# Expert picks beside attention: two attention stages by head group, paired rows from pick 80, GELU for four picks at a time

## The chip, the core and the metric

The kernel runs on one core of one Trainium2 chip. The metric is the device time of one execution, in microseconds (us), lower is better. The core has five engines, each with its own queue of instructions that it works through in order: PE (TensorE, matrix products; its weight loads are listed as PEld), DVE (VectorE), ACT (ScalarE), POOL (GpSimd) and SP (SyncE, which here only issues transfers). Engines wait for each other by semaphores. On-chip data lie in SBUF (128 partitions) and in PSUM, where PE writes.

## The reference, cut to what matters

One decoder layer on 1024 tokens of width 1024, all in float32. `rms`, `mla`, `dilated` and `memory_attention` stand for the full functions.

```python
proj = rms(x) @ w_in
mixed = concat(rms(mla(proj)), rms(dilated(proj)))     # 8 heads and 8 heads, 64 values each, causal
h = x + mixed @ w_out
h = h + memory_attention(rms(h), rms(mem))
xn = rms(h)
for each chunk of 128 tokens:                           # 8 heads, 16 experts each: 128 picks a token
    expert, g = product_key_top_k(xn @ w_q, sub_keys)
    a = gelu(einsum('cd,chkd->chk', xn, u_tab[expert]))
    h += einsum('chk,chkd->cd', g * a, v_tab[expert])
out = rms(h)
```

`u_tab` and `v_tab` have 16384 rows of 4 KB each. A token has 128 picks; a pick of a chunk takes one row of `u_tab` and one of `v_tab` for each of its 128 tokens, so 512 KB and 512 KB from device memory. There are 8 chunks, 1024 picks and 1.07 GB of rows in all.

## The kernel before

**Chunks.** The tokens are 8 chunks of 128, one token in each partition. Chunks 0 to 2 are projected and attended first, alone. From then on the picks run as one long stream, and all other work is woven into it.

**The stream.** The list `ROWS` fixes the order of the half picks: ("u", g) is the gather and dot product of pick g, ("v", g) the gather and weighted sum. With `PAIRS_FROM = 331`, the first 22 rows are u; then u and v alternate with v 22 picks behind; from row 662 (`PAIRS_AT`) row 2g is u of pick g and row 2g+1 its v, and one gather of 8 KB per token from `peer_uv` brings both into two neighbouring slots. Before that row, each half pick is its own gather of 4 KB per token from `peer_u` or `peer_v`. Landed rows lie in `ring`, 8 slots of 4 KB per partition, and in the last stage also in `e_more_slots`, 4 more. POOL issues a gather (L278) as soon as the slots' last users are done.

**What one pick costs the engines.** DVE multiplies the u row by x and sums it (L394, into `s_dots`). GELU and the product with the gate give the coefficient: below pick 320 (`ALONE_FROM`) for 16 picks at a time, on ACT (L296) and DVE (L382); from pick 320 on pick by pick on ACT (`coeff_alone`, L341 and L343). The v row is added by two engines, each for its own columns: ACT makes a diagonal matrix of the coefficient (L324, 3 buffers), PE multiplies it with the first columns of the row into a PSUM accumulator (L503), and DVE adds the others to `s_h` (mode "split", L401) or to `e_part` (last stage, L427).

**The stages.** `STAGES` says for each stretch of rows which work lies beside it and how many columns PE takes: to row 150 the choice of experts for chunks 0 to 2 (1024 columns); to row 300 the projection of chunks 3 to 7 (none, DVE adds all 1024); to row 640 the attention of chunks 3 to 7 (512); to row 2048 the memory attention and choice of experts of chunks 3 to 7 (768). Each stage is a block of its own. At its end all engines meet; what it needs is then loaded by SP, and its SBUF is freed. POOL issues gathers for 8 rows beyond the end before it meets the others.

**Weaving.** Inside a stage each engine's program is written as: a piece of the stage's own work, then `stream.<engine>(row)`, which emits the engine's stream work up to that row. In `attend` a unit is one head of one chunk; the order is chunk by chunk, 16 units each, and a unit of chunk t covers t+1 blocks of 128 keys. The order within unit n is:

- PE: turn the probabilities of n (L1490), scores of n+2 (L1430, L1434), weigh the values of n (L1447), stream rows.
- ACT: copy the turned probabilities of n (L1313), stream rows, exponential of n+1 (L1290).
- DVE: shift and mask the scores of n+1 (L1342), stream rows.

The list `rows_until` gives a unit rows in proportion to its key blocks plus 3. The output projection of chunk t (16 products, 32 matmul records, L1465) is one long unit in chunk t+1, with 44 more shares of rows; that of chunk 7 comes last, without rows. SP loads 9 mask and bias tables per chunk. ACT holds one set of functions at a time: the exponential, GELU and the square root each need another, and the program shows an ACT_TABLE_LOAD where it changes.

## Time and profile before

| | us |
|---|---|
| median of 3 runs | 3798.14 |
| fastest and slowest of them | 3781.03, 3800.05 |
| span of the profiled execution (first to last instruction) | 3789.9 |
| engines busy: PE, DVE, POOL, ACT | 2933.6, 2484.4, 1420.4, 1298.0 |
| projection stage beside the stream, rows 150 to 300 | 926.6 to 1235.7 |
| attention stage beside the stream, rows 300 to 640 | 1235.7 to 1865.6 |
| last stage, rows 640 to 2048 | 1865.6 to 3789.9 |

The profile is one execution of its own, with a span of 3789.9 us; the median of the runs is 8.2 us above that span. Busy time of an engine is the sum of its instructions; PE's ends are modelled. The DMA share is the mean busy share of the 16 DMA engines. Stage borders were read from SP's first transfers of each stage.

### The profile page before, as it was taken

Reading aid. Unit: us, or ns where it says so; the run is one execution under the profiler, and the core shown is the slowest. Engines: PE = TensorE matmul, PEld = TensorE weight load, DVE = VectorE, ACT = ScalarE, POOL = GpSimd, SP = SyncE. Lnnn points to the kernel's source line nnn. Section 1 sums busy time; section 2 is a strip of 40 time slices with the busy share of each in tenths; the row PEclk is TensorE's granted clock in tenths of the full one; section 3 lists DMA queues with packets and bytes.
Section 4 is the critical chain, followed back from the end, with each engine's and each line's share of the span. In section 5 each row is a group of like instructions: output and inputs, shape, how many; then the busy total and the mean of one; then the engine's idle time right before and its main releaser. Section 6 shows DMA issues by size and latency. Waiting matters only on the chain.

```text
span 3789.9 us, 34958 instructions
## 1 busy us (share of the span) xinstructions
PE 2933.6 (77%) x8920; PEld 1517.5 (40%) x8920; DVE 2484.4 (66%) x5699; ACT 1298.0 (34%) x3333; POOL 1420.4 (37%) x1367
## 2 busy tenths in 40 slices
PE   8797866984886598989689797787878777766665
PEld 6655533431443355555344343333333333322222
DVE  0321218786876477767437888877887887788765
ACT  1212312221121244444234544444443454344333
POOL 0000003443776376657423333333333333333332
PEclk9897888997898799999899999999989999999999
DMA  7844156777998999999889999999999999999998
GB/s 298 274 147 184 57 215 214 238 263 283 346 338 327 352 369 341 363 352 355 333 318 369 401 411 417 409 414 415 411 407 421 413 405 407 421 410 414 417 411 351
DMA packets 274454, 1297.10 MB, mean 342 GB/s; under 512 B 27888, under 2 KB 63088, under 8 KB 180464
## 3 DMA queue, kind: packets, MB, share of 16 engines
q0 software_dynamic: 195120, 1073.83, 72.2%
q1 hardware_dynamic: 74384, 203.74, 14.4%
q10 hardware_dynamic: 4752, 17.30, 1.2%
q8 instruction: 74, 1.21, 0.1%
q14 instruction: 124, 1.02, 0.1%
HBM read 1231.07 MB, written 63.70 MB: 342 GB/s over the span
## 4 chain that ended last, share of the span: by engine, by line
DMA 31%; issue 7%; DVE 5%; PE 4%; ACT 3%; POOL 0%; POOLq 0%; DVEq 0%; SPq 0%; ACTq 0%
DMA s_ring<-peer_uv,s_expert 17%; DMA e_more_slots<-peer_uv,s_expert 10%; PE e_acc L503 3%; DVE e_part L427 1%; PE e_product L1859 1%; DMA e_more_slots<-peer_v,s_expert 1%; DMA next_h<-e_h 1%; DMA e_h<-norm_ffn_row 1%; DMA s_scratch<-norm_final_row 1%; DVE s_ring L394 1%; ACT L341 1%; ACT s_diagonal L324 0%; ACT s_gate L343 0%; DVE s_dots L394 0%; DVE e_more_slots L394 0%
## 5 line engine op out<-in xcount | busy, mean ns | idle before, releaser
L503 PE MATMUL e_acc<-s_ring,s_diagonal 128*128 128x512 f32 (+1 forms) x2168 | 898.8, 543 | 379.6 <-ACT s_diagonal L324 352.8
L394 DVE CUSTOM_DVE_ANT_0 s_ring<-s_ring,e_x_copy 128x1024 f32<-128x1024 f32 x548 | 666.6, 1217 | 221.9 <-DMA s_ring<-peer_uv,s_expert 215.1
L503 PEld LDWEIGHTS e_acc<-s_ring,s_diagonal 128*128 128x128 f32 x2168 | 396.5, 199 | 943.5 <-ACT s_diagonal L324 587.5
L278 POOL DMA_INDIRECT s_ring<-peer_uv,s_expert x462 | 437.5, 947 | 783.1 <-DVE e_part L427 551.8
L278 POOL DMA_INDIRECT s_ring<-peer_u,s_expert x331 | 377.4, 1140 | 449.9 <-DVE s_expert L1796 230.8
L503 PE MATMUL e_acc<-e_more_slots,s_diagonal 128*128 128x512 f32 (+1 forms) x948 | 387.4, 536 | 153.9 <-ACT s_diagonal L324 146.3
L278 POOL DMA_INDIRECT s_ring<-peer_v,s_expert x325 | 373.2, 1148 | 332.0 <-PE e_acc L503 94.9
L341 ACT ACTIVATE s_dots<-s_dots 128x1 f32<-128x1 f32 x704 | 142.2, 202 | 961.3 <-DVE s_dots L394 959.0
L324 ACT ACTIVATE s_diagonal<-s_ident,s_gate 128x128 f32<-128x128 f32 x949 | 371.2, 399 | 223.0 <-PE e_acc L503 100.1
L278 POOL DMA_INDIRECT e_more_slots<-peer_uv,s_expert x231 | 217.6, 942 | 413.8 <-DVE e_part L427 273.5
L394 DVE CUSTOM_DVE_ANT_0 s_ring<-s_ring,s_x 128x1024 f32<-128x1024 f32 x245 | 299.5, 1222 | 104.6 <-DMA s_ring<-peer_u,s_expert 69.2
L394 DVE CUSTOM_DVE_ANT_0 e_more_slots<-e_more_slots,e_x_copy 128x1024 f32<-128x1024 f32 x231 | 281.4, 1218 | 108.0 <-DMA e_more_slots<-peer_uv,s_expert 104.9
L503 PEld LDWEIGHTS e_acc<-e_more_slots,s_diagonal 128*128 128x128 f32 x948 | 174.2, 201 | 403.1 <-ACT s_diagonal L324 259.7
L401 DVE SCALAR_TENSOR_TENSOR s_h<-s_ring,s_gate,s_h 128x512 f32<-128x512 f32 (+1 forms) x245 | 224.0, 914 | 76.4 <-DMA s_ring<-peer_v,s_expert 55.3
L1859 PE MATMUL e_product<-e_peer_scores,e_rows 128*128 128x512 f32 x512 | 249.6, 600 | 1.1 <-ACT e_rows L1632 1.1
L427 DVE SCALAR_TENSOR_TENSOR e_part<-s_ring,s_gate,e_part 128x256 f32<-128x256 f32 x474 | 226.9, 479 | 17.6 <-issue 8.4
L503 PE MATMUL a_acc<-s_ring,s_diagonal 128*128 128x512 f32 x340 | 187.7, 654 | 54.9 <-DMA s_ring<-peer_v,s_expert 30.1
L343 ACT ACTIVATE s_gate<-s_dots,s_gate 128x1 f32<-128x1 f32 x704 | 207.2, 294 | 22.9
L1313 ACT ACTIVATE a_probs_t<-a_turned 128x128 f32<-128x128 f32 (+7 forms) x128 | 83.3, 651 | 322.0 <-PE a_turned L1490 270.8
L1447 PE MATMUL a_heads_out<-values_rest,a_probs_t 128*128 128x64 f32 x960 | 127.5, 285 | 23.0 <-ACT a_probs_t L1313 9.3
L1342 DVE CUSTOM_DVE_ANT_0 a_probs<-a_scores,a_tables 128x128 f32<-128x128 f32 (+7 forms) x128 | 96.1, 753 | 72.3 <-PE a_scores L1430 42.5
L1447 PEld LDWEIGHTS a_heads_out<-values_rest,a_probs_t 128*128 128x128 f32 x960 | 120.2, 199 | 57.2 <-issue 28.1
(233 smaller groups left out, 3618.5 us busy)
## 6 DMA issues: line engine op xcount, KB each, us to landing
w_in_kept<-w_in SPq DMA_DIRECT2D x8, 1104.0 KB, 11.8
w_in_gained<-w_in_kept SPq DMA_DIRECT2D x8, 1104.0 KB, 10.2
p_w_in<-w_in_gained SPq DMA_DIRECT2D x8, 1104.0 KB, 19.0
f_w_big<-w_mem_kv SPq DMA_DIRECT2D x4, 2048.0 KB, 19.2
f_w_big<-peer_w_q_t SPq DMA_DIRECT2D x2, 4096.0 KB, 17.9
peer_scores<-f_stage_s SPq DMA_DIRECT2D x16, 512.0 KB, 8.5
e_mem_scores<-mem_scores SPq DMA_DIRECT2D x2, 4096.0 KB, 14.6
e_mem_values<-mem_values SPq DMA_DIRECT2D x2, 4096.0 KB, 25.0
```

What stands on the lines that cost most here:

```text
L278: pool.indirect_dma_start(out=to, out_offset=None, in_=table, in_offset=bass.IndirectOffsetOnAxis(ap=self.expert[c % PICK_BUFFERS][:, k:k ...
L324: act.activation(self.diagonal[:, made % DIAGONALS, :], self.ident[:, :], ACT.Copy, scale=self.coeff(g)).then_inc(self.diagonal_ready, 1)
L341: act.activation(self.active[:, k:k + 1], self.dots[:, k:k + 1], ACT.Gelu).then_inc(self.activated_alone, 1)
L343: act.activation(self.coeff(g), self.active[:, k:k + 1], ACT.Copy, scale=self.coeff(g)).then_inc(self.coeff_made, 1)
L394: dve.tensor_tensor_reduce(row, row, x[:, :], 1.0, 0.0, ALU.mult, ALU.add, self.dots[:, k:k + 1]).then_inc(self.u_used, 1)
L401: dve.scalar_tensor_tensor(self.h[:, rest], row[:, rest], self.coeff(g), self.h[:, rest], ALU.mult, ALU.add).then_inc(self.v_dve, 1)
L427: dve.scalar_tensor_tensor(part, row, self.coeff(g), part, ALU.mult, ALU.add).then_inc(self.v_dve, 1)
L503: last = pe.matmul(self.acc[:, at:to], self.diagonal[:, made % DIAGONALS, :], row[:, at:to], start=(n == group[0]), stop=(n == group[-1]))
L1313: act.activation(probs_t[:, u % 2, 0:P * nb], turned[:, 0:P * nb], ACT.Copy).then_inc(p_t_ready, 1)
L1342: dve.tensor_tensor_reduce(probs[:, u % 2, 0:nk], scores[u % 2][:, 0:nk], tables[:, i % SLOTS, 0:nk], -scale, 3e38, ALU.add, ALU.min, neg_ ...
L1447: last = pe.matmul(heads_out[:, HEAD * h:HEAD * (h + 1)], probs_t[:, u % 2, P * k:P * (k + 1)], keep["values"][:, k, HEAD * u:HEAD * (u + ...
L1859: made = pe.matmul(bank, b.rows[:, P * k:P * (k + 1)], table_of(number)[:, k, :], start=(k == 0), stop=(k == DT - 1))
```

## The change

Five things change together.

1. `PAIRS_FROM` goes from 331 to 80, and `ALONE_FROM` with it from 320 to 80. Gathers are paired from row 160 (was 662). Rows 138 to 159 are 22 v rows, and row 2g is u of pick g from there.
2. Each stage has its own number of further slots beside the ring: 6 in the projection, 10 in the first attention stage, 8 in the second, 4 in the last (was 0, 0, 4). PE takes 384 columns in the attention stages (was 512), DVE 640.
3. In the attention stages ACT makes coefficients for 4 picks at a time (`make_coeffs`): one GELU of 4 columns, 4 copies with the gate, 4 diagonals; DVE's additions lie 4 to 8 rows behind. In the projection stage it works pick by pick, and ACT's stream calls there are more.
4. The attention is split in two blocks, `attend_group` 0 (MLA, rows 304 to 448) and 1 (dilated, rows 448 to 640). A unit is still a head of a chunk, in the order head by head with the 5 chunks of a head together. All q of the group stay in SBUF; keys are loaded by head; one table serves all MLA units, and one each head of the dilated ones (9 loads of 512 KB, was 45 loads of 256 to 512 KB).
5. The 5 output projections come after the last unit of group 1, with 16 shares of rows each. The projection stage ends at row 304 (was 300).

```diff
-PAIRS_FROM = 331
+PAIRS_FROM = 80
+BATCH = 4
...
-            if n == wide_from:
-                free = list(range(RING, WIDE_RING)) + free
+            if n == start:
+                free = [slot for slot in free if slot < RING]
+            if n == start + RING:
+                free = list(range(RING, RING + self.extra[s])) + free
+                last_in = {slot: m for slot, m in last_in.items() if slot < RING}
...
+    def picks_due(self, n):
+
+        g = ROWS[n][1]
+        if not self.batched[self.stage_of[n]]:
+            return [g]
+        return list(range(g + 1 - BATCH, g + 1)) if g % BATCH == BATCH - 1 else []
...
-            if kind == "v" and self.pe_columns(n) > 0:
+            if kind == "v":
+                due = self.picks_due(n)
                 if g >= ALONE_FROM:
-                    self.coeff_alone(g)
+                    if due:
+                        self.make_coeffs(due)
...
+                for d in due if self.pe_columns(n) > 0 else []:
+                    made = self.pe_through[V_AT[d]]
+                    need(act, self.v_pe, made - DIAGONALS)
...
+    def make_coeffs(self, picks):
...
+        act.wait_ge(self.u_used, picks[-1] + 1)
+        act.activation(self.active[:, k:k + many], self.dots[:, k:k + many], ACT.Gelu).then_inc(self.activated_alone, many)
+        act.wait_ge(self.activated_alone, made + many)
+        for g in picks:
+            at = g % PICKS
+            act.activation(self.coeff(g), self.active[:, at:at + 1], ACT.Copy, scale=self.coeff(g)).then_inc(self.coeff_made, 1)
+        act.wait_ge(self.coeff_made, made + many)
...
+        if self.batched[self.stage_of[n]]:
+            behind = {0: [n - 8, n - 6], 1: [n - 6, n - 4]}.get(g % BATCH, [])
+            last = [n - 6, n - 4, n - 2, n]
+        else:
+            behind = [n - 2]
+            last = [n]
...
                 if more:
                     square_x(t + 1)
+                if woven:
+                    beside(stream.scalar, t, 3)
+                if more:
                     keep_x_t(t + 1)
...
+def attend_group(nc, io, group, first, end, mixed, stream, until):
...
+        UNITS = [(h, t, first + t + 1) for h in range(HEADS) for t in range(COUNT)]
...
+        weights = np.array([nb + 3 for _, _, nb in UNITS] + ([FINISH_WEIGHT] * COUNT if group == 1 else []))
...
+            for n, (h, t, nb) in enumerate(UNITS):
+                act.wait_ge(p_turned, n + 1)
+                act.activation(probs_t[:, n % 2, 0:P * nb], turned[:, 0:P * nb], ACT.Copy).then_inc(p_t_ready, 1)
+                stream.scalar(rows_until[n])
+                if n < LAST:
+                    softmax(n + 1)
...
+            if group == 1:
+                pe.wait_ge(w_loaded, 16)
+                turn_mixed(0)
+                for t in range(COUNT):
+                    project(t, (rows_until[LAST + t], rows_until[LAST + 1 + t]))
+                    if t + 1 < COUNT:
+                        turn_mixed(t + 1)
...
-PICK_FIRST, PROJECT_REST, ATTEND_REST = 150, 300, 640
-STAGES = [(PICK_FIRST, "pe", D), (PROJECT_REST, "split", 0), (ATTEND_REST, "split", BANK), (len(ROWS), "pe", 3 * D // 4)]
+PICK_FIRST, PROJECT_REST, ATTEND_MLA, ATTEND_REST = 150, 304, 448, 640
+STAGES = [Stage(PICK_FIRST, "pe", D), Stage(PROJECT_REST, "split", 0, 6), Stage(ATTEND_MLA, "split", 3 * P, 10, True),
+          Stage(ATTEND_REST, "split", 3 * P, 8, True), Stage(len(ROWS), "pe", 3 * D // 4, 4)]
```

**ACT's queue in the attention stage.** `a_probs` is the exponential, `a_probs_t` the copy of the turned probabilities, `s_dots` GELU, `s_diagonal` a diagonal. Before, in chunk 6 (896 keys):

```order
L1313 ACTIVATE a_probs_t<-a_turned 128x896
L324 ACTIVATE s_diagonal<-s_ident,s_gate 128x128 x2
L1290 ACTIVATE a_probs,a_sums<-a_probs,a_neg_max 128x896
L1313 ACTIVATE a_probs_t<-a_turned 128x896
L296 ACT_TABLE_LOAD
L296 ACTIVATE s_dots<-s_dots 128x16
L324 ACTIVATE s_diagonal<-s_ident,s_gate 128x128 x10
L1290 ACT_TABLE_LOAD
```

Now, late in the MLA stage (`s_gate` is the copy that makes a coefficient):

```order
L1647 ACTIVATE g_probs_t_g<-g_turned_g 128x640
L1624 ACTIVATE g_probs_g,g_sums_g<-g_probs_g,g_neg_max_g 128x768
L1647 ACTIVATE g_probs_t_g<-g_turned_g 128x768
L373 ACT_TABLE_LOAD
L373 ACTIVATE s_dots<-s_dots 128x4
L377 ACTIVATE s_gate<-s_dots,s_gate 128x1 x4
L355 ACTIVATE s_diagonal<-s_ident,s_gate 128x128 x4
L1624 ACT_TABLE_LOAD
L1624 ACTIVATE g_probs_g,g_sums_g<-g_probs_g,g_neg_max_g 128x896
```

The diagonals of one or two picks in every unit become those of four picks in every second or third unit, and GELU, its table load and the one for the next exponential come with each such group; before they came once in 16 picks.

**PE's queue in the attention stage.** `a_acc` is the stream's product, the rest is attention. Before:

```order
L1490 MATMUL a_turned<-s_ident,a_probs 128x128 x6
L1430 MATMUL a_scores_3<-mla_k_t_rest,a_q_mla 128x512
L1430 MATMUL a_scores_3<-mla_k_t_rest,a_q_mla 128x256
L1447 MATMUL a_heads_out<-values_rest,a_probs_t 128x64 x6
L503 MATMUL a_acc<-s_ring,s_diagonal 128x512 x2
```

Now:

```order
L1792 MATMUL g_turned_g<-s_ident,g_probs_g 128x128 x5
L1749 MATMUL g_scores_g<-g_k_t_g,g_q_g 128x512
L1749 MATMUL g_scores_g<-g_k_t_g,g_q_g 128x384
L1761 MATMUL g_heads_out_g<-g_values_g,g_probs_t_g 128x64 x5
L1792 MATMUL g_turned_g<-s_ident,g_probs_g 128x128 x6
L1749 MATMUL g_scores_g<-g_k_t_g,g_q_g 128x512 x2
L1761 MATMUL g_heads_out_g<-g_values_g,g_probs_t_g 128x64 x6
L560 MATMUL g_acc_g<-s_ring,s_diagonal 128x384
L560 MATMUL g_acc_g<-g_more_slots_g,s_diagonal 128x384 x3
```

The stream's products, 512 wide and two in most units, are now 384 wide and four in a row, with one or two units between them that have none.

**ACT's queue in the projection stage.** `p_x_pair` is the square of the next chunk's x. Before:

```order
L948 ACTIVATE p_c_scaled,p_c_stat<-p_pair_b 128x256
L951 ACT_TABLE_LOAD
L951 ACTIVATE p_c_stat<-p_c_stat,p_eps 128x1
L952 ACTIVATE p_c_stat<-p_c_stat,p_eps 128x1
L956 ACTIVATE p_dqk<-p_pair_c 128x1024
L933 ACTIVATE p_x_pair,p_x_stat<-p_x_pair 128x1024
```

Now:

```order
L373 ACTIVATE s_dots<-s_dots 128x1
L377 ACTIVATE s_gate<-s_dots,s_gate 128x1
L1014 ACTIVATE p_dqk<-p_pair_c 128x1024
L991 ACTIVATE p_x_pair,p_x_stat<-p_x_pair 128x1024
L993 ACT_TABLE_LOAD
L993 ACTIVATE p_x_stat<-p_x_stat,p_eps 128x1
L373 ACT_TABLE_LOAD
L373 ACTIVATE s_dots<-s_dots 128x1
L377 ACTIVATE s_gate<-s_dots,s_gate 128x1
```

The square, and with it the root that DVE's scaling of the next chunk waits for, now stands behind GELUs, each of which waits for a dot product of DVE.

## Rows read from the trace of the kernel before

**Rows 1.** The page: span, and DMA share in tenths, in 40 equal slices
```profile
span 3789.9 us, 34958 instructions
...
DMA  7844156777998999999889999999999999999998
```

**Rows 2.** Stretches: us, busy us (count) by engine, PE clock, DMA share, GB/s
```profile
core 0: us, PE busy (x) PEld busy (x) DVE busy (x) ACT busy (x) POOL busy (x), PEclk, DMA share, GB/s
...
926.60:1235.70 309.10, 229.69 (x685) 126.75 (x685) 219.69 (x322) 52.70 (x91) 202.40 (x150) 0.86 0.92 337
1235.70:1300.00 64.30, 30.22 (x83) 15.60 (x84) 23.08 (x44) 11.94 (x27) 18.18 (x18) 0.63 1.00 361
...
1865.60:1990.00 124.40, 86.35 (x228) 44.98 (x229) 37.57 (x71) 39.35 (x106) 28.22 (x30) 0.83 0.88 344
1990.00:3780.00 1790.00, 1348.41 (x3393) 616.11 (x3391) 1409.44 (x3383) 759.64 (x2243) 640.18 (x678) 0.96 1.00 408
1235.70:1865.60 629.90, 540.75 (x2268) 316.99 (x2268) 421.61 (x731) 248.89 (x486) 386.29 (x340) 0.93 0.94 350
```

**Rows 3.** The page's groups, gathers on POOL: busy, mean ns, idle before, releasers
```profile
L278 POOL DMA_INDIRECT s_ring<-peer_uv,s_expert x462 | 437.5, 947 | 783.1 <-DVE e_part L427 551.8
L278 POOL DMA_INDIRECT s_ring<-peer_u,s_expert x331 | 377.4, 1140 | 449.9 <-DVE s_expert L1796 230.8
```

**Rows 4.** The chain that ended last, its last piece: start, us, what
```profile
3764.18 9.87 DMA s_ring<-peer_uv,s_expert
```

**Rows 5.** PE in time order, unit of chunk 5: start, us, what
```profile
1447.13 0.82 PE L1490 MATMUL a_turned<-s_ident,a_probs 128*128 128x128 f32 x6
...
1450.36 1.08 PE L503 MATMUL a_acc<-s_ring,s_diagonal 128*128 128x512 f32 x2
```

**Rows 6.** ACT in order of time, the same chunk, with a table load
```profile
1457.14 0.81 ACT L1313 ACTIVATE a_probs_t<-a_turned 128x768 f32<-128x768 f32 x1 [0.48 <-PE a_turned L1490]
1457.85 0.68 ACT L324 ACTIVATE s_diagonal<-s_ident,s_gate 128x128 f32<-128x128 f32 x2
1458.55 1.28 ACT L1290 ACT_TABLE_LOAD   x1
1459.84 0.94 ACT L1290 ACTIVATE a_probs<-a_probs,a_neg_max 128x768 f32<-128x768 f32 x1
```

**Rows 7.** Groups of the attention stage: busy us, mean ns, idle before
```profile
L394 DVE CUSTOM_DVE_ANT_0 s_ring<-s_ring,s_x 128x1024 f32<-128x1024 f32 x170 | 207.9, 1223 | 71.9 <-DMA s_ring<-peer_u,s_expert 61.9 <-issue 9.0 <-DMA s_x<-next_x 0.4
...
L503 PE MATMUL a_acc<-s_ring,s_diagonal 128*128 128x512 f32 x340 | 187.7, 654 | 54.9 <-DMA s_ring<-peer_v,s_expert 30.1 <-ACT s_diagonal L324 14.4 <-issue 10.2
L401 DVE SCALAR_TENSOR_TENSOR s_h<-s_ring,s_gate,s_h 128x512 f32<-128x512 f32 x170 | 127.7, 751 | 56.3 <-DMA s_ring<-peer_v,s_expert 43.5 <-DMA s_h<-next_h 5.4 <-issue 4.7
...
L1465 PE MATMUL a_turned<-a_w_out,a_mixed_t 128*128 128x512 f32 x160 | 76.1, 598 | 0.0
```

**Rows 8.** Whom DVE waited for in the attention stage: us, times, longest
```profile
DVE s_ring L394 <- DMA s_ring<-peer_u,s_expert: 61.9, 67, 4.6
DVE s_h L401 <- DMA s_ring<-peer_v,s_expert: 43.5, 42, 8.0
```

**Rows 9.** PE in time order, start of the attention stage
```profile
1255.87 3.75 PE L1430 MATMUL a_scores<-mla_k_t_rest,a_q_mla 96*128 96x512 f32 x4 [14.13 <-DMA a_q_mla<-mla_q_t]
...
1268.73 1.94 PE L1447 MATMUL a_heads_out<-values_rest,a_probs_t 128*128 128x64 f32 x8 [6.36 <-DMA values_rest<-kept_values]
```

**Rows 10.** The last stage's products, groups of the page, and the coefficient's copy
```profile
L503 PE MATMUL e_acc<-s_ring,s_diagonal 128*128 128x512 f32 (+1 forms) x2168 | 898.8, 543 | 379.6 <-ACT s_diagonal L324 352.8
...
L343 ACT ACTIVATE s_gate<-s_dots,s_gate 128x1 f32<-128x1 f32 x704 | 207.2, 294 | 22.9
```

**Rows 11.** Whom DVE waited for in the projection stage, its steady part
```profile
DVE s_h L401 <- DMA s_ring<-peer_v,s_expert: 11.5, 14, 2.8
...
DVE s_ring L394 <- DMA s_ring<-peer_u,s_expert: 6.7, 9, 1.3
```

**Rows 12.** A group of the projection stage on ACT
```profile
L956 ACT ACTIVATE p_dqk<-p_pair_c 128x1024 f32<-128x1024 f32 x5 | 5.1, 1024 | 55.4 <-PE p_pair_c L1091 45.3 <-DVE s_scratch L483 10.2
```

448 lines of the change are left out of this document (325 added, 123 removed).

## The prediction

> **What bounds the kernel now.** I read the page's slices first, then stretches by stage, then the order of instructions inside a stage. After the projection starts the transfers are busy nearly all the time [rows 1], but not at one rate: 350 GB/s in the attention stage at a share of 0.94, 408 GB/s in the last stage at 1.00 [rows 2]. Scaled to the same share that is 372 against 408. The first takes its rows in gathers of 4 KB per token, the second in gathers of 8 KB. The last stage is bound by transfers: its chain is a row of gathers of about 9.87 us each, several in flight [rows 4], while PE is busy 1348 and DVE 1409 of 1790 us [rows 2]. The change leaves its 1408 rows alone, so whatever is gained must come from the 309.1 us of projection and the 629.9 us of attention [rows 2].
>
> In the attention stage two limits lie close together. DVE waited 61.9 us for u rows and 43.5 us for v rows [rows 8], so transfers hold it back. PE is busy 541 of 630 us [rows 2], and in a unit of chunk 5 it works without a gap: its own work takes from 1447.13 to 1450.36, that is 3.23 us, and the stream's products follow at once [rows 5]. ACT has 249 us of work there [rows 2]. It is the engine that gets new work.
>
> **Transfers in the attention stages.** Before: 350 GB/s for 629.9 us is 220 MB [rows 2]. The change drops 13.0 MB of tables (45 loads of 256 to 512 KB, 17.7 MB, become 9 of 512 KB, 4.7 MB) and 4 half picks (2.1 MB). The remaining 205 MB take 503 us at the last stage's 408 GB/s [rows 2], and 550 us at the 372 that 4 KB gathers reach. I take 408, since the gathers are those of the last stage and the slots are 18 and 16 instead of 12. So transfers alone would allow the stages to shrink by 127 us. POOL has half the gathers to issue, 947 ns each instead of 1140 [rows 3]; it bounds neither.
>
> **The engines in the attention stages.** A unit with no stream work on PE takes its 3.23 us, 3.3 with a hand-over [rows 5]. A unit with a group of four picks goes by ACT, since the next exponential stands behind the whole group. Counted from the exponential that starts it, for 768 keys: PE's turning and a hand-over 0.75; the copy 0.71 until the next instruction starts [rows 6]; table load 1.28 [rows 6]; GELU 0.21, an estimate from the short instructions; four copies with the gate, 4 x 0.29 = 1.16 [rows 10]; four diagonals, the fourth waiting for the first product because there are three buffers, 1.6, an estimate from 0.68 for two [rows 6]; table load 1.28 and the exponential 0.94 [rows 6]. Sum 7.9, and 0.5 for DVE's last dot product of the group arriving late: 8.4 us. PE's own work in such a unit would be 3.3 and four products of 384 columns. One of 512 columns took 187.7 / 170 = 1.10 us [rows 7]; idle waits are in that, so I count 0.75 of 0.87, or 0.66. That is 5.9 us, so 2.5 us of PE idle per group is the price of batching with the table loads.
>
> There are 136 rows in the 40 MLA units, 17 groups, and 150 rows in the 40 dilated ones, 18.75 groups. With 35.75 group units and 44.25 others: 35.75 x 8.4 + 44.25 x 3.3 = 446 us. The five output projections now stand alone: 76.1 / 5 = 15.2 us each [rows 7], with turning, hand-overs and 3.4 picks about 19, so 95 us. The first eight rows of both stages take 10 us.
>
> **Starts and ends.** Before, the first scores came 20.2 us after the stage's start and the first weighing 33.0 us after it, behind 3 MB of keys and 4 MB of values [rows 9]; the 64 us there ran at a granted clock of 0.63 [rows 2]. Now the first scores wait for one head's keys, one q and one table, 1.3 MB, so I take 10 us for the MLA stage. The second stage costs a start that was not there, 10 us, and the end of the first (five squares of ACT at about 0.6, a root with its table load, five scalings of DVE, the barrier) 12 us. The last end is 6 us. Together 38 us; the bound is 25 if the loads land behind stream work, 60 if each start costs what it does now.
>
> Sum: 446 + 95 + 10 + 38 = 589 us of engines against 503 of transfers. Two limits this close with few slots between them do not overlap fully, and a batch holds four to six of its 8 or 9 pairs of slots; I add 16 us. **605 us against 629.9, so -25 us.** Bounds: 560 with full overlap and each group at 7.9 or less, 670 with groups at 10 us (35.75 x 1.6 = 57 more).
>
> [...] In the trace nothing stands around a table load: the diagonals end at 1458.53, the load starts at 1458.55 and ends at 1459.83, and the exponential starts at 1459.84 [rows 6]. [...]
>
> **The projection stage.** It is DVE's: 220 of 309 us busy [rows 2], with additions of all 1024 columns. Gone: its waits for rows, 11.5 and 6.7 us [rows 11], less what stays, so -16. New: ACT makes each coefficient and waits for DVE's dot products before its own work. In each of four chunks DVE's scaling of the next x waits for the copy and the square behind the last GELU, 1.02 us each [rows 12], a table load 1.28 [rows 6] and a root, 4.2 us, of which one addition covers 1.3: 4 x 3 = +12. In the same way DVE waits for the root of the compressed rows, 5 x 1.7 = +8. Seven more v rows and three fewer u rows on DVE at about 1.3 us each (a dot product is 1.22 [rows 7]): +5. Net about +9; I keep +6, since paired gathers also shorten the landing of a chunk's other loads. Bounds -20 and +25.
>
> **The first and the last stage.** Up to row 150 there are 6 more v and 6 fewer u; PE gets more and DVE less, and I count nothing (bounds -8 and +10). After row 640, the 22 v rows that opened the last stage are now 11 picks, so before row 705, while chunk 3's memory attention runs, PE has 11 products fewer: 4 records of 898.8 / 2168 = 0.41 us each [rows 10], 1.66 us, 18 us in all. PE is busy 86 of 124 us there and the transfer share 0.88 [rows 2]; a third of it shows, -6 (bounds -18 and +5, since DVE gets 11 dot products more).
>
> **Sum.** 3789.9 - 25 + 6 + 0 - 6 = 3765 us of span. The median of the runs is 8.2 us above the profiled span, so **3773 us**, 0.7% below 3798.14.
>
> **Rivals.**
>
> - *Lock step.* ACT's group waits for the fourth dot product, PE for ACT, the release of slots for PE, and the next gathers for the slots. If DVE or a gather is late in most groups, a group unit costs 10 us and not 8.4. For it: four to six pairs of 8 or 9 are held, so two or three gathers are in flight at times, where the last stage keeps about four [rows 4]. Against it: a group cycle is one group unit and about 1.2 others, 12.4 us, and DVE has 11 us of work in it: four dot products of 1.3 with their read-out, four additions of 640 columns at 0.9 (751 ns for 512 [rows 7]) and 2.2 shifts of about 0.9. It gives 35.75 x 1.6 = +57 and +15 more in the projection, so 3845 us. It decides from a group unit of 9.5 us on.
> - *Transfers were the only limit.* PE's 541 busy us [rows 2] are partly waits for rows, and ACT's group hides behind PE. Then attention takes 545 us: 3713. For it: 105 us of DVE's waits [rows 8]. Against it: PE works gaplessly in the unit shown [rows 5].
> - *Nothing moves.* The gain in transfers is spent on group units (9.1 us instead of 8.4, +25) and the time is that of now, 3798. For it: PE was the second limit all along.
> [...]
>
> **Chances.** Forecast 0.44, lock step 0.23, transfers only 0.14, nothing moves 0.17, table loads 0.02. A measurement of this kernel tells about 0.5%, 19 us, from no change. The forecast's own range is 3745 to 3800; a fifth of it lies within 19 us. So faster 0.44 x 0.8 + 0.14 = 0.49, same 0.09 + 0.17 = 0.26, slower 0.25. The range from 3708 to 3842 leaves out the better end of the second rival and the upper half of the first.
>
> **What would show it.** Right: the attention stages at 590 to 620 us together with a transfer share well under 0.94; DVE's waits for rows nearly gone; ACT with 83 table loads instead of 32 in them; PE waiting for the exponential behind a group for 2 to 3 us; the last stage at 408 GB/s and 1918 us. Wrong: a group unit of 10 us or more, or PE without idle in group units; a projection stage over 335 us; the last stage's rate changed.

## The result, and the profile after

The changed kernel took 3846.53 us, the median of four runs (3834.90 to 3847.70). The kernel before, on the same chip, took 3792.59 (3781.03 to 3800.05). The ratio is 1.0141, 95% interval 1.0116 to 1.0166: it is slower by 1.4%, where 0.7% faster was forecast. The time is 4.5 us above the upper end of the range and within 2 us of the rival called lock step (3845).

First the page of the changed kernel: its span, the granted clock and the transfer share in 40 slices (before: [rows 1]).

```profile
span 3845.7 us, 35059 instructions
...
PEclk9897878997998898789979999999999999999999
DMA  7844156778898987878599999999999999999998
```

Attention lies in slices 14 to 20. There the transfer share was 8 or 9 throughout; now it is 8, 7 or 5 from slice 15 on: rows no longer come as fast as they can. The stages follow, cut where SyncE issues the first transfer of each (columns as in [rows 2]): projection, both attention stages, the output projections within them, and the last stage.

```profile
933.60:1244.80 311.20, 228.28 (x685) 125.41 (x685) 222.91 (x319) 100.63 (x242) 121.01 (x78) 0.86 0.89 342
1244.80:1926.00 681.20, 536.75 (x2264) 336.51 (x2264) 437.79 (x729) 364.75 (x735) 202.48 (x168) 0.86 0.80 302
1816.80:1926.00 109.20, 93.38 (x264) 46.42 (x264) 50.90 (x79) 31.14 (x74) 23.06 (x19) 0.94 0.63 240
1926.00:3845.00 1919.00, 1411.19 (x3576) 649.08 (x3576) 1455.04 (x3466) 799.10 (x2342) 663.01 (x700) 0.95 0.99 404
```

The span grew by 55.8 us, from 3789.9 to 3845.7. Attention grew by 51.3 (681.2 after 629.9), the projection by 2.1 (311.2 after 309.1), all ahead of the projection by 7.0 (933.6 after 926.6), and the last stage shrank by 4.6 (from 1924.3 to 1919.7). The 7.0 us can't be put down to the change: in the experiments below, all of which share the code ahead of the projection with the changed kernel, the projection began anywhere from 922.1 to 938.8. So the question is attention. There the transfer share fell to 0.80 from 0.94, PE's busy time is as before (537 after 541 us) in a stage 51 us longer, and ACT's went from 249 to 365 us.

Next the waits of the MLA stage, from 1265 to 1505 us, of all engines: who waited for whom, us in total, times, longest.

```profile
ACT g_probs_t_g L1647 <- PE g_turned_g L1792: 70.6, 40, 16.7
...
DVE g_probs_g L1676 <- PE g_scores_g L1749: 33.0, 8, 16.7
...
PE g_acc_g L560 <- ACT s_diagonal L355: 23.9, 16, 4.0
...
PE g_scores_g L1749 <- DMA g_q_g<-mla_q_t: 14.9, 1, 14.9
...
ACT s_diagonal L355 <- PE g_acc_g L560: 11.3, 16, 1.2
...
ACT L373 <- DVE s_dots L428: 8.5, 6, 3.3
...
DVE s_ring L428 <- DMA s_ring<-peer_uv,s_expert: 0.7, 2, 0.4
```

DVE's waits for rows, 61.9 and 43.5 us before [rows 8], are 0.7 here and 8.4 in all of attention. In their place each of three engines waits for another: PE for ACT's diagonals 16 times, once in each group, ACT for PE 16 times at the fourth diagonal, DVE for PE's scores.

And one group unit in order of time (start, us, engine, what; in brackets the idle time before and who ended it). It answers to [rows 5, 6]. Here s_dots is the tile of dot products, g_turned_g the turned probabilities, g_acc_g the bank in which PE adds rows.

```profile
1390.19 0.19 ACT L1624 ACTIVATION_READ_ACCUMULATOR g_probs_g<-g_probs_g,g_neg_max_g 128x1 f32 x1
1390.43 0.76 PE L1792 MATMUL g_turned_g<-s_ident,g_probs_g 128*128 128x128 f32 x5 [0.20 <-ACT g_probs_g L1624]
...
1391.23 0.71 ACT L1647 ACTIVATE g_probs_t_g<-g_turned_g 128x640 f32<-128x640 f32 x1 [0.85 <-PE g_turned_g L1792]
...
1392.67 1.28 ACT L373 ACT_TABLE_LOAD   x1 [0.73 <-DVE s_dots L428]
...
1393.96 0.20 ACT L373 ACTIVATE s_dots<-s_dots 128x4 f32<-128x4 f32 x1
1394.20 0.85 ACT L377 ACTIVATE s_gate<-s_dots,s_gate 128x1 f32<-128x1 f32 x4
...
1395.09 0.99 ACT L355 ACTIVATE s_diagonal<-s_ident,s_gate 128x128 f32<-128x128 f32 x3
1395.54 4.32 PE L560 MATMUL g_acc_g<-s_ring,s_diagonal 128*128 128x384 f32 x8 [1.78 <-ACT s_diagonal L355]
...
1397.23 0.40 ACT L355 ACTIVATE s_diagonal<-s_ident,s_gate 128x128 f32<-128x128 f32 x1 [1.15 <-PE g_acc_g L560]
1397.65 1.28 ACT L1624 ACT_TABLE_LOAD   x1
...
1398.94 0.94 ACT L1624 ACTIVATE g_probs_g<-g_probs_g,g_neg_max_g 128x768 f32<-128x768 f32 x1
...
1400.03 0.44 PE L1792 MATMUL g_turned_g<-s_ident,g_probs_g 128*128 128x128 f32 x2 [0.16 <-ACT g_probs_g L1624]
```

From the end of one exponential to the end of the next it is 9.6 us. ACT stands idle only for the turning (0.85), DVE's fourth dot (0.73) and PE's first product (1.15). PE turns again 0.16 us after the exponential.

This unit is not the typical one. The next table adds up ACT's time by term over all 34 group units of attention (my sums from ACT's instructions in order of time).

| term of a group unit, us | forecast | this unit | mean of 34 |
|---|---|---|---|
| waiting for PE's turning | 0.75 | 0.85 | 1.82 |
| copy | 0.71 | 0.71 | 0.89 |
| waiting for DVE's fourth dot | 0.5 | 0.73 | 0.46 |
| two table loads | 2.56 | 2.58 | 2.59 |
| GELU, four copies with the gate | 1.37 | 1.13 | 1.13 |
| four diagonals with the wait for PE's first product | 1.6 | 2.56 | 2.32 |
| exponential with its read-out | 0.94 | 1.04 | 1.05 |
| sum | 8.4 | 9.6 | 10.2 |

The largest difference is the turning, which PE cannot begin before it has ended the work of the unit before. In a unit of the dilated stage ACT's exponential and its read-out ended at 1583.67, but PE was still weighing values, and ACT then waited 1.67 us:

```profile
1583.65 1.10 PE L1761 MATMUL g_heads_out_g<-g_values_g,g_probs_t_g 128*128 128x64 f32 x8
1584.59 0.72 PE L1792 MATMUL g_turned_g<-s_ident,g_probs_g 128*128 128x128 f32 x5
```

DVE's fourth dot was late in only 13 of the 34 units.

Taken the same way, from ACT's exponentials in order of time, all of attention splits as in this table (my grouping of the trace; "plain" units hold no GELU).

| part of attention | forecast | measured |
|---|---|---|
| group units | 35.75 x 8.4 = 300 | 34 x 10.2 = 347 |
| plain units | 44.25 x 3.3 = 146 | 44 x 3.05 = 134 |
| starts of both stages, with the first eight rows | 30 | 28.8 + 24.7 = 54 |
| ends of both | 12 + 6 = 18 | 18.9 for the first, with its last unit (the last end is in the row below) |
| five output projections | 95 | 109 |
| end of a chunk's sum inside attention | none | 19 |
| overlap that is not full | 16 | none |
| sum | 605 | 681 |

A start runs from the stage's first transfer to the end of its first exponential (13.7 and 15.5 us) and on to the second (15.0 and 9.2 beyond a plain unit, waits for the queries above all). The chunk's end is one unit of 21.6 us around 1652.

### The profile page after: what moved, and what is told of

Same layout as the page of the kernel before. It is cut to its first block and busy times, and to the rows that moved or that the text cites. A ratio compares the mean times of both kernels' runs of the same rounds, so it can differ in the third digit from the quotient of the medians.

```text
span 3845.7 us, 35059 instructions
## 1 busy us (share of the span) xinstructions
PE 2925.1 (76%) x8896; PEld 1534.4 (40%) x8896; DVE 2504.1 (65%) x5693; ACT 1463.4 (38%) x3730; POOL 1148.8 (30%) x1116
## 5 line engine op out<-in xcount | busy, mean ns | idle before, releaser
L306 POOL DMA_INDIRECT s_ring<-peer_uv,s_expert x590 | 615.0, 1042 | 1205.7 <-DVE e_part L482 607.5
L373 ACT ACTIVATE s_dots<-s_dots 128x1 f32<-128x1 f32 (+1 forms) x818 | 165.4, 202 | 1128.2 <-DVE s_dots L428 1126.7
L560 PE MATMUL e_acc<-e_more_slots,s_diagonal 128*128 128x256 f32 (+1 forms) x936 | 376.3, 528 | 157.7 <-ACT s_diagonal L355 151.1
L355 ACT ACTIVATE s_diagonal<-s_ident,s_gate 128x128 f32<-128x128 f32 x942 | 366.6, 399 | 165.3 <-PE e_acc L560 83.3
L377 ACT ACTIVATE s_gate<-s_dots,s_gate 128x1 f32<-128x1 f32 x944 | 264.4, 293 | 26.6
L464 DVE SCALAR_TENSOR_TENSOR s_h<-s_ring,s_gate,s_h 128x640 f32<-128x640 f32 (+1 forms) x128 | 132.2, 1032 | 53.5 <-DMA p_sin<-sin 26.2
L306 POOL DMA_INDIRECT s_ring<-peer_u,s_expert x80 | 78.0, 975 | 289.4 <-DVE s_expert L2089 238.3
L428 DVE CUSTOM_DVE_ANT_0 s_ring<-s_ring,s_x 128x1024 f32<-128x1024 f32 x120 | 145.4, 1220 | 12.3 <-DMA s_ring<-peer_uv,s_expert 5.9
L1749 PE MATMUL g_scores_g<-g_k_t_g,g_q_g 64*128 64x512 f32 (+7 forms) x288 | 129.7, 569 | 23.8 <-DMA g_q_g<-mla_q_t 14.9
L2152 PE MATMUL e_product<-e_mem_scores,e_rows 128*128 128x512 f32 x256 | 129.9, 624 | 8.2 <-DMA e_mem_scores<-mem_scores 7.1
L1761 PEld LDWEIGHTS g_heads_out_g<-g_values_g,g_probs_t_g 128*128 128x128 f32 x960 | 119.4, 197 | 41.7 <-ACT g_probs_t_g L1647 21.0
L2152 PE MATMUL e_product<-e_mem_values,e_rows 128*128 128x512 f32 x256 | 129.9, 622 | 2.2 <-ACT e_rows L1925 2.2
```

Of the source, the lines that this page charges most:

```text
L306: pool.indirect_dma_start(out=to, out_offset=None, in_=table, in_offset=bass.IndirectOffsetOnAxis(ap=self.expert[c % PICK_BUFFERS][:, k:k ...
L355: act.activation(self.diagonal[:, made % DIAGONALS, :], self.ident[:, :], ACT.Copy, scale=self.coeff(d)).then_inc(self.diagonal_ready, 1)
L373: act.activation(self.active[:, k:k + many], self.dots[:, k:k + many], ACT.Gelu).then_inc(self.activated_alone, many)
L377: act.activation(self.coeff(g), self.active[:, at:at + 1], ACT.Copy, scale=self.coeff(g)).then_inc(self.coeff_made, 1)
L428: dve.tensor_tensor_reduce(row, row, x[:, :], 1.0, 0.0, ALU.mult, ALU.add, self.dots[:, k:k + 1]).then_inc(self.u_used, 1)
L464: dve.scalar_tensor_tensor(self.h[:, rest], self.row(n)[:, rest], self.coeff(g), self.h[:, rest], ALU.mult, ALU.add).then_inc(self.v_dve, 1)
```

## The experiments

Ratios are to the kernel before on the same chip, with their 95% intervals. Chips differ: the kernel before had medians from 3792.6 to 3812.0 on them. The borders of attention in each trace are SyncE's first transfers, and the same kernel's attention took 681.1 and 677.5 us on two chips, so differences under some 5 us in the traces say nothing.

| kernel | ratio | attention, us |
|---|---|---|
| changed | 1.0141 [1.0116, 1.0166] | 681.1 |
| changed, again | 1.0130 [1.0113, 1.0147] | 677.5 |
| no table loads in groups | 0.9938 [0.9910, 0.9965] | 617.6 |
| four diagonals | 1.0069 [1.0042, 1.0096] | 666.7 |
| queries first | 1.0139 [1.0112, 1.0166] | 690.1 |
| PE's products one unit later | 1.0572 [1.0542, 1.0602] | 856.5 |
| exponential first | 1.0213 [1.0185, 1.0240] | 711.4 |
| GELU pick by pick | one run, 3957.3 us | 795.5 |
| tanh form | 1.0020 [1.0004, 1.0035] | 639.7 |
| tanh form, four diagonals | 1.0018 [1.0002, 1.0034] | 643.0 |
| gathers after queries | 1.0084 [1.0052, 1.0115] | 684.5 |
| tanh form, gathers after queries | 0.9998 [0.9978, 1.0017] | 642.0 |
| the same, 32 rows more in attention | 1.0060 [1.0042, 1.0078] | 695.9 |
| PE's waits filled | 1.0107 [1.0087, 1.0128] | 677.1 |
| 32 rows fewer | 1.0186 [1.0161, 1.0210] | 673.3 |
| tanh, late gathers, 32 rows fewer | 1.0077 [1.0062, 1.0092] | 633.4 |
| rows one unit later | 1.0220 [1.0197, 1.0244] | 710.0 |
| the same, four diagonals, late gathers | 1.0220 [1.0192, 1.0248] | 710.5 |

**The table loads taken away.**

```diff
-        act.activation(self.active[:, k:k + many], self.dots[:, k:k + many], ACT.Gelu).then_inc(self.activated_alone, many)
+        act.activation(self.active[:, k:k + many], self.dots[:, k:k + many], ACT.Copy if many > 1 else ACT.Gelu).then_inc(self.activated_alone, many)
```

> In the two attention stages the GELU of four picks is replaced by a plain copy of the dots, so the weights of those picks (and with them the output) leave GELU out; ACT then needs no table load inside a group unit. Everything else stands. My theory (ACT works in order between one exp and the next, and PE waits for it, so what ACT does in a group unit is on the path): two loads of 1.28 us in each of 34 group units go, 87 us; PE's product that overlaps the second load takes some back, so the two attention stages fall from 681 us to about 600 to 625 and the kernel from 3846 us to 3765 to 3790; a group unit takes 7.3 to 8.3 us. Rival one (rows or their slots hold the stage, ACT's idle merely follows): attention stays within 10 us of 681. Rival two (PE at its lower clock holds the group unit, because its products come late anyway): only the load ahead of the GELU counts, 44 us, 3803 us, group unit 8.4 to 9.

Attention in that kernel, as one stretch, and below it the largest group of table loads left in it on ACT; three more lie at the roots:

```profile
1249.60:1867.20 617.60, 511.27 (x2264) 328.29 (x2264) 435.19 (x729) 260.68 (x658) 193.53 (x168) 0.88 0.87 333
```

```profile
L1624 ACT ACT_TABLE_LOAD x3 | 3.8, 1283 | 9.0 <-DVE s_scratch L538 9.0
...
```

Six loads are left of 83, and attention is 60 to 64 us shorter: 0.8 us for each load of 1.28. Group units take 7.2 us in the MLA stage (median 6.8) and 8.4 in the dilated one. Over all 34 they fell from 10.2 to 7.8 us, that is by 1.2 us for each load, while plain units grew from 3.05 to 3.43. The theory's numbers held, both rivals' did not: the loads are on the path. Without them the kernel is 0.6% faster than the one before, but the kernel before has 32 loads in attention itself. The 51 that the change added come to 41 of attention's 51 us (an estimate: 51 x 0.8). The rest may lie in parts that this run leaves alone, such as the second start.

**GELU pick by pick.** `batched` is left off in both attention stages.

```diff
-... Stage(ATTEND_MLA, "split", 3 * P, 10, True), Stage(ATTEND_REST, "split", 3 * P, 8, True), ...
+... Stage(ATTEND_MLA, "split", 3 * P, 10), Stage(ATTEND_REST, "split", 3 * P, 8), ...
```

> As the changed kernel, but in the two attention stages the GELU comes pick by pick, so that ACT changes tables twice for each of 168 picks instead of for each group of four. My theory (loads stand on PE's path): 126 more pairs of loads of 2.56 us = 323 us at most, less what a wait beside them takes back; attention 850 to 1000, kernel 4010 to 4170. Rival (ACT's loads lie beside PE's products when they come singly): under 750, kernel under 3920.

Attention took 795.5 us and the kernel 3957, between the theory and its rival. The expectation missed on the number of loads. The trace has no load at the lines of the copies and the diagonals (L377, L355), so picks of one unit share theirs; it has these in attention:

```profile
L373 ACT ACT_TABLE_LOAD x85 | 109.1, 1283 | 10.7 <-DVE s_dots L428 5.2 <-DVE s_scratch L538 3.9
...
L1624 ACT ACT_TABLE_LOAD x80 | 102.6, 1283 | 1.4
```

With six more at two other lines that is 171 loads instead of 83, and attention is 114 to 118 us longer. That is 1.3 us for each added load, its whole length, and an upper bound. The edit also turns 42 GELUs into 168, 25 us more of ACT's work, and brings DVE's additions closer behind their rows, and there is one run only. From both sides the price of a load is 0.8 to at most 1.3 us.

**The fourth diagonal.** The two attention stages get one more buffer, g_fourth, and the wait goes by the last user of the buffer.

```diff
-                    need(act, self.v_pe, made - DIAGONALS)
-                    act.activation(self.diagonal[:, made % DIAGONALS, :], self.ident[:, :], ACT.Copy,
+                    need(act, self.v_pe, self.diagonal_after[made])
+                    act.activation(self.diagonal_of(made), self.ident[:, :], ACT.Copy,
```

> A fourth diagonal buffer in the two attention stages; ACT's fourth diagonal no longer waits for PE's first product (1.15 us in the unit read). My theory: the second table load and the exp start about 1.2 us earlier, but PE's own four products end hardly before the exp did, so the gain is between 0.3 and 1.2 us for 34 units: 10 to 40 us, attention 641 to 671, kernel 3806 to 3836. If PE's products are what ends last in a group unit (rival: PE holds it), the gain is under 10 us and the kernel stays at 3838 to 3847.

The kernel gained 0.6 to 0.7% of the kernel before (1.0069 after 1.0130 and 1.0141), some 25 us, and the group unit in the MLA stage fell from 9.7 or 9.8 to 9.0 us. The two traces of the changed kernel put attention's gain at 11 or 14 us, less than the times do. Over all 34, group units fell by 1.0 us; plain units grew by 0.4 (from 3.05 to 3.49), so part of the gain came back as waits for PE's turning. The direction is the theory's: the wait for PE's first product was on the path.

**Which engine ends the unit: PE's waits filled.** PE turns the constant tile 12 times, into the bank of the turned probabilities while it is free, ahead of a group's products.

```diff
+            if self.batched[s] and self.picks_due(n) and self.idle_bank is not None:
+                for _ in range(12):
+                    pe.transpose(self.idle_bank[:, 0:P], self.ident[:, :], self.ident[:, :])
```

> As the changed kernel, and in the two attention stages PE turns a constant tile 12 times into a bank that nobody reads, ahead of the products of each group, where it waited 1.8 to 2 us for the first diagonal. Theory one (part of the price of the lock step is PE's clock, granted 0.86 after 0.93 because PE idles in each group): the granted clock of attention rises to 0.9 or more, PE's products take 0.43 instead of up to 0.69 us each pair of records, attention falls by 10 to 40 us, kernel at 0.998 to 1.011 of the kernel before. Rival (the lower clock comes from something else, or its price lies in the waits anyway): clock up or not, attention within 8 us of the changed kernel's, or longer by what the 12 turnings reach beyond the wait, up to 20 us.

Attention as one stretch, and the same group unit on PE:

```profile
1248.70:1925.80 677.10, 552.03 (x2684) 367.80 (x2684) 438.27 (x729) 364.64 (x735) 195.01 (x168) 0.91 0.80 304
```

```profile
1399.33 1.48 PE L553 MATMUL g_turned_g<-s_ident 128*128 128x128 f32 x12
1401.28 2.85 PE L564 MATMUL g_acc_g<-s_ring,s_diagonal 128*128 128x384 f32 x8 [0.46 <-ACT s_diagonal L356]
1405.02 0.87 PE L1796 MATMUL g_turned_g<-s_ident,g_probs_g 128*128 128x128 f32 x6 [0.90 <-ACT g_probs_g L1628]
```

The stretch of the eight records alone, first in the changed kernel, then with the waits filled:

```profile
1395.50:1399.90 4.40, 4.32 (x8) 2.23 (x8) 3.94 (x7) 3.22 (x6) 1.60 (x2) 0.65 0.61 259
```

```profile
1401.30:1404.10 2.80, 2.80 (x8) 1.41 (x8) 2.59 (x4) 2.35 (x5) 1.11 (x1) 1.00 0.99 415
```

After 1.78 us of idleness PE had a granted clock of 0.65 on average here (0.50 up to 1397.2, 0.75 after it); after the turnings it had 1.00, and the eight records took 2.85 us instead of 4.32, that is 0.71 instead of 1.08 a pair. But the two lines come from two chips, and the turnings do not explain them. On the chip of the second, the changed kernel had 1.00 and 2.85 us in this same unit as well, after the same 1.78 us of idleness. Over all of attention the clock rose on that chip from 0.87 to 0.91, and the stage took 677.1 us after 677.5.

This is no proof that a lower granted clock costs nothing, since gains and losses stand side by side. ACT's fourth diagonal waits for PE's first product. Here are two of these waits in the changed kernel on that chip, and below them the same two with the waits filled:

```profile
1298.36 0.40 ACT L355 ACTIVATE s_diagonal<-s_ident,s_gate 128x128 f32<-128x128 f32 x1 [0.42 <-PE g_acc_g L560]
...
1612.34 0.40 ACT L355 ACTIVATE s_diagonal<-s_ident,s_gate 128x128 f32<-128x128 f32 x1 [1.15 <-PE g_acc_g L560]
```

```profile
1309.08 0.40 ACT L356 ACTIVATE s_diagonal<-s_ident,s_gate 128x128 f32<-128x128 f32 x1 [0.63 <-PE g_acc_g L564]
...
1622.34 0.40 ACT L356 ACTIVATE s_diagonal<-s_ident,s_gate 128x128 f32<-128x128 f32 x1 [0.42 <-PE g_acc_g L564]
```

At the later of the two waits the products ran at a granted clock of 0.51, and at 1.00 with the waits filled: the wait fell by 0.73 us and the unit from 11.2 to 10.5. At the earlier one the clock was 1.00 in both kernels, the turnings ran into the product's time, and the unit grew from 9.4 to 9.6. Of the 34 group units 12 became shorter and 12 longer; their mean hardly moved, and what plain units won (4 us) the two starts lost. So a granted clock of 0.51 in place of 1.00 is on the path of a group unit: by 0.7 us in this wait, and by more where the products, 5.46 us long in the slow one of the two units, outlast ACT's exponential and the next turning comes late. This filling gave back about as much as it took. In the group units of the first trace of the changed kernel 16 waits at the fourth diagonal took 0.9 to 1.2 us, all at a granted 0.50, and 17 took 0.41 or 0.42 at 1.00, so an estimate of the clock's price in this wait alone is 16 x 0.7 = 11 us. The ratio, 1.0107 after 1.0130, has intervals that overlap.

The changed kernel on that chip:

> The changed kernel once more, on the chip that runs the next three, as what their traces are compared with. Expected 1.0116 to 1.0166 of the kernel before, attention 680 to 692 us.

**ACT's order alone: the exponential first.**

```diff
-                stream.scalar(rows_until[n])
                 if n < LAST:
                     softmax(n + 1)
+                stream.scalar(rows_until[n])
```

> ACT takes the exp of the next attention unit before its work on the rows of this one, in the two attention stages; every instruction stays, and the number of table loads too. The rows' work of a group then stands between that exp and the copy of the next turned probabilities, and PE's four products, which lay under the second load and the exp, stand bare ahead of the next turning. My theory (ACT and PE take turns: load, GELU, diagonals, then PE's products, then the turning): copy 0.71, exp 0.94, load 1.28, GELU 0.2, copies 0.85, first diagonals 0.6 to 1.0, products 4.1, turning 0.8 = 9.5 to 9.9 us for a group unit against 9.8, and the load ahead of the next exp falls to the plain unit behind it: attention 670 to 700, kernel within 0.5% of the changed one (1.009 to 1.019 of the kernel before). Rival (the exp alone holds PE, so whatever stands ahead of it is the price): the group unit falls to about 7, attention under 630, kernel at 1.000 or less of the kernel before.

A group unit in that kernel, from ACT's copy to PE's next turning:

```profile
1398.81 0.70 ACT L1647 ACTIVATE g_probs_t_g<-g_turned_g 128x640 f32<-128x640 f32 x1 [0.85 <-PE g_turned_g L1792]
...
1399.41 0.93 ACT L1624 ACTIVATE g_probs_g<-g_probs_g,g_neg_max_g 128x768 f32<-128x768 f32 x1
...
1400.45 1.28 ACT L373 ACT_TABLE_LOAD   x1
...
1403.32 4.54 PE L560 MATMUL g_acc_g<-s_ring,s_diagonal 128*128 128x384 f32 x8 [1.97 <-ACT s_diagonal L355]
...
1407.70 0.49 PE L1792 MATMUL g_turned_g<-s_ident,g_probs_g 128*128 128x128 f32 x3
```

Now the products stand bare: PE turns only when they end at about 1407.7 (the granted clock from their start to there is 0.62), and the load ahead of the next exponential follows behind. Group units took 11.2 us. The rival, that the exponential alone holds PE, fell. The theory was right on the mechanism and 1.4 us short on the unit, so the kernel came out at 1.0213, just above its band. In the order of the change, in the unit read, all products but the first lie beside the second load and the exponential; in this order all stand in the path. How much of it a higher clock would give back no run shows.

**PE's products one unit later**, with four diagonals.

```diff
                 weigh(n)
-                stream.tensor(rows_until[n])
+                stream.tensor(rows_until[n - 1] if n > 0 else begin)
```

> Four diagonals as above, and PE takes the products of a group's rows one attention unit later, behind the next unit's turning and product, so that the turning no longer stands in PE's queue behind products that wait for ACT's diagonals. My theory (lock step of ACT and PE): a group unit is then turn 0.75, copy 0.71, two loads 2.56, GELU 0.2, four copies 0.85, four diagonals 1.3, exp 0.94 = 7.3 us and some late starts, 7.5 to 8.3 instead of 9.8; 34 units give 50 to 75 us: attention 606 to 631, kernel 3770 to 3797. Rival (table loads alone are on the path, PE is not): no more than the fourth diagonal gives, 3806 to 3836. Rival (slots or DVE hold it): a row stays longer in its slot, so it gets no faster, 3840 or more.

This was my worst miss: 4.2% slower than the changed kernel, where 1.3 to 2.0% faster was expected. GpSimd's waits from 1290 to 1500 us, first of this kernel, then of the changed one:

```profile
POOL s_ring L316 <- PE g_acc_g L570: 62.4, 5, 16.5
POOL g_more_slots_g L316 <- PE g_acc_g L570: 59.3, 8, 16.0
```

```profile
POOL g_more_slots_g L306 <- PE g_acc_g L560: 48.1, 7, 11.5
POOL s_ring L306 <- PE g_acc_g L560: 22.8, 5, 7.1
```

And ACT's largest wait in the same window, in the same order:

```profile
ACT g_probs_t_g L1658 <- PE g_turned_g L1803: 105.3, 25, 9.9
```

```profile
ACT g_probs_t_g L1647 <- PE g_turned_g L1792: 49.5, 36, 1.9
```

The next gathers wait for PE's late products, 122 instead of 71 us. But DVE waited for no row in this window; over all of attention its waits for rows came to 93 us after 8. What the window shows first is another thing: the products of a group now stand ahead of the next turning, when ACT has nothing to do, and no longer beside ACT's second load. At 1403.71 ACT had waited 7.89 us for a turning behind eight records of products. So the rival was right in sign, and the slots are a part of it, but PE and ACT taking turns is the larger wait. How the loss splits between the two no run shows. The clock went to 0.73 and the transfer share to 0.63. My unit-by-unit sum had left out both.

**ACT and PE both one unit later, VectorE as it was.**

```diff
-                stream.scalar(rows_until[n])
+                stream.scalar(rows_until[n - 1] if n > 0 else begin)
...
-                stream.tensor(rows_until[n])
+                stream.tensor(rows_until[n - 1] if n > 0 else begin)
```

> ACT's and PE's work on the rows of an attention unit comes one unit later, VectorE's stays, so that ACT no longer waits for the fourth dot of a group (0.7 us in the unit read, 2.0 us in the kernel with fewer rows). My theory: the order of ACT and PE against each other is kept, so only VectorE's lateness goes: 15 to 30 us of attention, kernel at 1.005 to 1.010 of the kernel before. Rival (a row's slot comes free one unit later, GpSimd's gathers and with them VectorE come late, as with PE's products one unit later, 1.057): 1.016 or more.

> The same with the fourth diagonal buffer and the late gathers at both starts; GELU stays exact and on its own table. The three gains added (0.7% of the fourth diagonal, 0.4% of the starts, 0.4 to 0.8% of this order): kernel at 0.994 to 1.000 of the kernel before. Rival (slots): 1.010 or more.

Both came out at 1.022: the rival's number. DVE's waits from 1290 to 1500 us, first in the later one, then in the changed kernel:

```profile
DVE s_h L464 <- issue: 48.9, 15, 6.1
```

```profile
DVE s_h L464 <- issue: 13.9, 8, 3.4
```

The profile names no releaser for this wait. I read it as DVE's additions to h reaching the head of its queue before ACT has made their coefficients, with the next maximum behind them. ACT's wait for the dot is gone from this window. The gathers wait longer for PE's products, as the rival says (98 us after 71), but DVE waited for no row there, so its mechanism is not shown. Each of three shifts of one engine against the others lost.

**GELU on the table of the exponential.** Four VectorE instructions and one tanh replace GELU and the four copies. It leaves the exact GELU out for the picks of attention and computes GELU's tanh form, which is close to the exact one but not the same function.

```diff
+            act.activation(self.curve[:, 0, :], self.curve[:, 1, :], ACT.Tanh, scale=0.7978845608).then_inc(self.curved, 1)
...
+        dve.scalar_tensor_tensor(self.curve[:, 0, :], dots, 0.044715, dots, ALU.mult, ALU.mult).then_inc(self.cubed, 1)
+        dve.scalar_tensor_tensor(self.curve[:, 1, :], self.curve[:, 0, :], 1.0, dots, ALU.add, ALU.mult).then_inc(self.curve_asked, 1)
+        dve.scalar_tensor_tensor(dots, self.curve[:, 0, :], 1.0, dots, ALU.add, ALU.mult).then_inc(self.activated_alone, BATCH)
+        dve.scalar_tensor_tensor(gate, dots, 0.5, gate, ALU.mult, ALU.mult).then_inc(self.coeff_made, BATCH)
```

> In the two attention stages GELU of four picks is computed by its tanh form, 0.5 x (1 + tanh(0.798 (x + 0.0447 x^3))): four small VectorE instructions and one ACT tanh, with the gate in the last of them, so that ACT's four scaled copies go as well. If the tanh needs no table load of its own beside the exp (the trace will show it), a group has no load. My theory: the two loads (63 us of the attention stages in the run without loads) and the 0.85 us of copies leave the path, two hand-overs between VectorE and ACT come in, 0.3 to 0.5 us: group unit 6.4 to 7.3 us, attention 595 to 620, kernel at 0.988 to 0.995 of the kernel before. Rival (VectorE waits in order for the tanh and comes late with the next maximum): attention 640 or more, kernel above 1.000. If the tanh sits in a table of its own, nothing is gained: 1.01 or more.

> The tanh form as in the run before, and a fourth diagonal buffer in the two attention stages (which alone gave 14 us of attention). My theory: with the loads gone the exp comes sooner after the diagonals, so the fourth diagonal's wait for PE's first product weighs the same or more: another 10 to 25 us, attention 575 to 605, kernel at 0.982 to 0.991 of the kernel before. Rival (PE's own products and the transfers hold the stage once the loads are gone): as the run before within 5 us.

The tanh took hardly a load of its own beside the exponential (5 loads at its line in 42 groups, as many as at the roots). Attention fell to 640 us and the kernel to 1.002, which takes back six sevenths of the loss and no more; expected was 0.988 to 0.995. That is the edge of the rival's range (640 us or more, above 1.000). A row of VectorE in attention tells of one cost:

```profile
L458 DVE SCALAR_TENSOR_TENSOR s_dots<-g_curve_g,s_dots 128x4 f32<-128x4 f32 x42 | 6.8, 163 | 32.6 <-ACT g_curve_g L379 32.6
```

VectorE spends 27 us on the four (6.8 each) and stands 32.6 us for the tanh, in order, with the next maximum behind. ACT in turn waits 95 us for the tanh's argument, where it waited 60 for the dots. That is the rival's mechanism. The fourth diagonal gave nothing here (1.0018), as its rival had it; which engine then ends the unit is not shown.

**The starts.** First the queries ahead of the values; then the values first, and GpSimd's gathers only when both have landed; then the latter with the tanh form.

```diff
-            sp.dma_start(values[:, :, :], io["kept_values"][:, :, columns]).then_inc(values_loaded, 16)
             for t in range(1, COUNT):
                 load_q(t)
+            sp.dma_start(values[:, :, :], io["kept_values"][:, :, columns]).then_inc(values_loaded, 16)
```

> The queries of chunks 4 to 7 are loaded before the values (2 MB) in each of the two attention stages. My theory of the starts (PE waited 14.9 and 8.9 us for the second unit's queries, behind the values and five pairs of rows): the first product of probabilities and values then waits for the values instead, so 5 to 9 us come back in each start, kernel 3828 to 3838. If the start is held by the sum of all transfers and not by their order, nothing changes (3843 to 3850).

```diff
+            pool.wait_ge(values_loaded, 16)
+            for t in range(COUNT):
+                pool.wait_ge(q_loaded[t], 16)
             stream.gpsimd(stream.ahead(until))
```

> As the changed kernel, but in the two attention stages GpSimd starts the gathers of rows into the new slots only when the values and the queries have landed (it issued five gathers, 5.2 MB, in the first 7 us of the stage, beside 7.6 MB that the attention wants). My theory of the starts (the second unit's queries wait for all that is in front of or beside them): each start loses about 8 to 12 of its 27 to 30 us, attention 657 to 668 after 681, kernel at 1.008 to 1.011 of the kernel before. Rival (the rows come late instead, and what the attention wins the stream loses): attention within 5 us of 681, 1.013 to 1.016.

> The tanh form of the run with no table loads in attention, and the late gathers at the two starts. If both gains stand side by side, attention falls from 640 to 618 to 630 and the kernel from 1.002 to 0.996 to 1.000 of the kernel before. Rival (with the loads gone the transfers of rows are nearly the bound, share 0.85, so gathers that start later are missed later): 1.001 to 1.004.

With the queries first, PE waits for the values instead, and longer than it waited for the queries:

```profile
1287.21 1.94 PE L1761 MATMUL g_heads_out_g<-g_values_g,g_probs_t_g 128*128 128x64 f32 x8 [23.31 <-DMA g_values_g<-kept_values]
```

Nothing is gained (1.0139), and attention is 9 us longer. With the gathers late, the wait for the queries fell from 14.9 to 5.0 us:

```profile
1264.27 2.50 PE L1752 MATMUL g_scores_g<-g_k_t_g,g_q_g 96*128 96x512 f32 x4 [5.04 <-DMA g_q_g<-mla_q_t]
```

Both fit a start that is held by the sum of what is under way. The kernel's ratio fell to 1.0084, its interval's upper end just at the lower ends of the changed kernel's two, but attention in the trace is 684.5 us, no shorter. Time and trace disagree, and with the tanh form the gain was 0.2% with overlapping intervals. That the gathers' delay pays is not settled.

**Rows moved in and out of attention.** Attention's borders move, ahead in the tanh form with late gathers (448 and 640 become 456 and 672, and the border behind the first memory attention goes from 705 to 708), then back (440 and 608) in the changed kernel and in the tanh form.

> The tanh form and the late gathers, and 32 more rows beside attention: its stages end at rows 456 and 672 instead of 448 and 640. A row costs 1.36 us in the last stage (1920 us for 1408 rows) and, by group and plain units of the tanh run (7.6 to 8.0 against 3.8 us for eight rows), 0.5 us beside attention; so 32 rows give 27 us, less what the first front of the last stage loses by being squeezed into 36 rows instead of 65, up to 20 us. Kernel at 0.988 to 0.998 of the kernel before. Rival (attention is held by transfers, where a row costs 1.28 us anyway): no change against the run with the tanh form and the late gathers alone.

> As the changed kernel, with 32 rows fewer beside attention: its stages end at rows 440 and 608. In the tanh kernel 32 rows more made attention longer by 54 us (1.7 us a row) and the last stage shorter by 35. Theory (a row beside attention costs more than one in the last stage, 1.36 us, since a group unit takes 6.8 us more than a plain one for eight rows and a second group can fall into the same unit): attention 50 to 60 us shorter, last stage 40 to 44 longer, kernel 0 to 20 us faster than the changed one, 1.009 to 1.0145 of the kernel before. Rival (0.85 us a row, by group and plain units alone): attention 27 us shorter, last stage 44 longer, 17 us slower, 1.0185.

> The tanh form, the late gathers and 32 rows fewer beside attention, the mirror of the kernel with 32 rows more (1.006). Theory (rows beside attention cost 1.7 us with the tanh form too): attention 642 less 40 to 55 = 587 to 602 us, last stage 1919 plus 40 to 44, kernel at 0.995 to 1.000 of the kernel before. Rival (the extra rows were dear only because the first front was squeezed and the slots ran out; on this side a row costs 0.5 to 1 us): attention 610 to 626, kernel at 1.003 to 1.008.

Both directions lose. 32 rows more made attention 54 us longer and the last stage 35 shorter (1884.0 after 1919.0). 32 fewer made it 4 to 9 us shorter and the last stage 32 to 38 longer. The last stage is worth 1.0 to 1.2 us a row throughout; a row in attention costs 1.7 us on one side and under 0.3 on the other, so no price per row or per group holds. With 32 fewer the changed kernel came out at its rival's ratio (1.0185 told, 1.0186 measured), but by luck: attention fell by 4 us where the rival had 27. Part of it may be where a group falls. With fewer rows the MLA stage took 280.1 us instead of 271.3, and ACT waited for the fourth dot longer (1290 to 1500 us, fewer rows first):

```profile
ACT L373 <- DVE s_dots L428: 13.8, 7, 2.0
```

```profile
ACT L373 <- DVE s_dots L428: 5.2, 5, 1.6
```

In the group unit of 11.8 us that I read there, from 1338 us on, a maximum of 1.09 us stood right ahead of DVE's fourth dot, and ACT waited 1.97 us for it. The second of the two lines is from the changed kernel on the same chip.

No version ran measurably faster than the kernel before, save the one that leaves GELU out.

## Why the prediction was wrong, point by point

- **What bounds the kernel, the last stage, the projection: right.** The last stage took 1919.7 us (forecast 1918) at 404 GB/s, the projection +2.1 (forecast +6), and DVE's waits for rows vanished. The 3 us that the +6 takes off for loads that land sooner no run shows: the loads of x into `p_x_pair` took 10.4 us in the median, where they took 9.5 before. The attention stages had 83 table loads, as counted.
- **Where it failed: the group unit, 8.4 us forecast, 10.2 measured, 47 us more in the sum.** Two terms were too small. PE's turning and a hand-over were put at 0.75; ACT waited 1.82 for it on average, because PE still had work of the unit before. The four diagonals were put at 1.6 with the wait for PE's first product; they took 2.3 on average and 2.56 in the unit above. There the product ran at a granted 0.50 during the wait of 1.15; in 17 group units of that trace it had 1.00, the wait was 0.42, and the term would be 1.8 (an estimate: 2.56 less 0.73). The two loads were right to 0.03, and the dot, put at 0.5, was 0.46. The four copies took 0.3 less than forecast. I had the rival's condition, a group unit over 9.5 us, and argued against it with DVE's 11 us of work in a cycle of 12.4. That compares sums, and of the wrong engine: DVE was not late on average. The order of PE's queue had to be followed.
- **The starts: 30 forecast, 54 measured, 24 us.** I took the first scores for the end of a start. They came at 11.1 us, where I had 10, but the second unit's queries were queued behind the values and beside five new gathers, 15 us more.
- **The output projections: 95 forecast, 109 measured, and 19 us at a chunk's end** that the sum did not have: ACT waits 9.1 us for DVE's last scaling, and DVE 6.8 of them for a row of weights from device memory. The kernel before has such an end too, inside its 629.9 us; a sum built up from units must carry it.
- **Plain units: 3.3 forecast, 3.05 measured, -12 us**, and the 16 us for overlap that is not full did not appear, since the transfers, at a share of 0.80, are no limit any more.
- **The rivals.** Lock step, with chance 0.23, came true at its time, but only half by its mechanism. PE and ACT do wait for each other in each group, and gathers wait for PE. But its condition, that DVE or a gather is late in most groups, did not hold: the dot was late in 13 of 34 units, and its wait is 0.46 us on average over all. Its 57 us in group units were 47, and its 15 in the projection were 2; the starts, the output projections and the chunk's end took their place. So its 3845 is in part luck. *Transfers only* was wrong: with no table loads in group units attention took 618 us, not 545. The chance of 0.02 on table loads was not too low: a diagonal ends and the load of 1.28 us starts within 0.02 us (1397.63 and 1397.65), and an added load cost 1.3 us at most.
- **The range** ended at lock step's middle. A rival that needs only a unit 1.1 us longer, of which several parts were estimates from single rows, deserved its whole width.

## What to carry to other kernels

When work is put between two links of a chain that crosses engines, count as its price its full time on the engine in order, table loads too, times the number of units, unless the trace shows slack there; here each load cost 0.8 us of its 1.28 in the stage and 1.2 in the group unit. Before batching a function beside another, count the switches per link of the chain and look for a form on the table that is already there. A unit sum can fall short, as the group unit's 8.4 us did of the 10.2 measured: for each hand-over, ask what may stand ahead of the awaited instruction on its queue, and don't shift one engine's share of a circle without following the other engines' queues and the buffers back to the gathers.

## What the hardware showed

The granted clock of attention fell from 0.93 to 0.86, in a stage where PE waits for the diagonals of a group, 0.3 to 4.0 us at a time outside the two starts and 1.06 in the median. PE's records for the same products took 4.32 us at a granted 0.65 and 2.85 at 1.00. Idle time alone does not tell which: after the same 1.78 us, in the same unit of the same kernel, one trace has 0.65 and another 1.00. Filling the idle time with constant turnings brought the stage's clock from 0.87 to 0.91, and the stage's time hardly moved (677.1 us after 677.5): 12 of 34 group units became shorter and 12 longer. A lower granted clock showed its price where another engine waits for a product: ACT waited 1.15 us for the first of a group at a granted 0.50 and 0.42 at 1.00. A clock row has to be followed to the wait that it makes longer, and an averaged stage time can hide it. And a tanh in place of GELU took almost no table loads beside the exponential: in 42 groups the trace has 5 loads at the tanh, where the changed kernel has 40 at GELU and 37 at the exponentials behind it.
